# First stage: each token tile rooted, scaled and turned as it lands, into eight banks

### What is the reference?

```python
h = x * rsqrt(mean(x * x, -1) + 1e-6) * norm      # rms_norm
dx = token_shift(h) - h                           # the token before, less this one
x_r, x_w, x_k, x_v, x_a, x_g = (h + dx * mu[i] for i in range(6))
k = x_k @ w_in[:, 1024:2048]
w_lo = tanh(x_w @ w_in[:, 4096:4160]);  a_lo = x_a @ w_in[:, 4160:4224]
...
```

### What does the change do?

ACT now squares all four token tiles, and takes the root of each right behind its squares. DVE takes each reciprocal and scales that tile, the last one in two halves. PE transposes tile t as soon as it is scaled, its eight channel tiles into eight banks (channel tile c in bank (c + 3) % 8); each bank is full with the last token tile. The turn of the banks is then set so that "low" and all behind it get the banks that they have now. In "low", the HT matmuls of a step wait for the copy of their channel tile, the DX matmuls for the difference, and the first DX matmul for the scaled weights. ACT's rounding of the mix and DVE's mix and split each come one channel tile later in their loops, and ACT issues the fetch of the rest of the constants behind all four squares, not behind two.

```diff
--- before.py
+++ after.py
@@ -350,7 +350,7 @@
         out_stored = [sem(f"out_stored{i}") for i in range(4)]
         act_steps, dve_steps, pool_steps = sem("act_steps"), sem("dve_steps"), sem("pool_steps")
         k_inverse, k_spread = sem("k_inverse"), sem("k_spread")
-        x_summed, x_rooted, dx_ready, low_scaled = [sem(n) for n in ("x_summed", "x_rooted", "dx_ready", "low_scaled")]
+        x_rooted, dx_ready, low_scaled = [sem(n) for n in ("x_rooted", "dx_ready", "low_scaled")]
         x_squared, x_scaled, mixed = sem("x_squared"), sem("x_scaled"), sem("mixed")
         k_scaled, k_squared = sem("k_scaled"), sem("k_squared")
         csum_ready, decays_ready, kmod_ready, rk_ready, kappa_ready, bonus_done = [
@@ -539,19 +539,27 @@
 
 
             pe.wait_ge(consts_here, 32)
-            pe.wait_ge(x_scaled, NT)
-            for c in range(KT):
-                o = next_bank(("hT", c))
-                for t in range(NT):
-                    last = nc.tensor.transpose(o[:, t * P:(t + 1) * P], V[:, t, c * P:(c + 1) * P], ident)
-                full(last, ("hT", c))
+            turned_h = [out_bank(("hT", c), (c + 3) % 8) for c in range(KT)]
+            turn[0] = 2
+            for t in range(NT):
+                pe.wait_ge(x_scaled, t + 1)
+                for c in range(KT):
+                    if t == NT - 1 and c == KT // 2:
+                        pe.wait_ge(x_scaled, NT + 1)
+                    last = nc.tensor.transpose(turned_h[c][:, t * P:(t + 1) * P], V[:, t, c * P:(c + 1) * P], ident)
+                    if t == NT - 1:
+                        full(last, ("hT", c))
 
             w = weights()
             o = next_bank("low")
-            pe.wait_ge(low_scaled, 2)
             for k in range(KT):
-                pe.wait_ge(dx_ready, k + 1)
                 for wk, x in ((w, HT[:, k, 1:T + 1]), (WMU, DX[:, k, :])):
+                    if wk is w:
+                        stored(pe, ("hT", k))
+                    else:
+                        pe.wait_ge(dx_ready, k + 1)
+                    if wk is WMU and k == 0:
+                        pe.wait_ge(low_scaled, 2)
                     for m in range(2):
                         last = mm(o[side[m], :], wk[:, k, 64 * m:64 * m + 64], x, start=(k == 0 and wk is w),
                                   stop=(k == KT - 1 and wk is WMU), skip_group_check=True)
@@ -1236,19 +1244,14 @@
             act.dma_start(VECS, vecs).then_inc(consts_here, 16)
             act.wait_ge(dve_steps, 1)
             A(CST[:, 7:8], CST[:, 6:7], ACT.Sqrt)
-            for t in (0, 2):
+            for t in range(NT):
                 act.wait_ge(x_here[t], 16)
-                own.did(A(XI[0][:, 2 * t:2 * t + 2, :], V[:, t, :].rearrange("p (a b) -> p a b", a=2), ACT.Square,
+                own.own(A(XI[0][:, 2 * t:2 * t + 2, :], V[:, t, :].rearrange("p (a b) -> p a b", a=2), ACT.Square,
                           accum_out=ssq[:, t:t + 1]))
+                if t == 0:
+                    act.wait_ge(consts_here, 32)
+                A(rstd[:, t:t + 1], ssq[:, t:t + 1], ACT.Sqrt, bias=eps, scale=1.0 / D).then_inc(x_squared, 1)
             act.dma_start(CON[:, first:], consts[:, first:]).then_inc(consts_rest, 16)
-            act.wait_ge(consts_here, 32)
-            act.wait_ge(x_summed, 2)
-            own.wait()
-            A(rstd, ssq, ACT.Sqrt, bias=eps, scale=1.0 / D).then_inc(x_squared, 1)
-            act.wait_ge(x_rooted, 1)
-            for t in (2, 3):
-                act.wait_ge(x_here[t], 16)
-                A(V[:, t, :], V[:, t, :], ACT.Copy, scale=rstd[:, t:t + 1]).then_inc(x_scaled, 1)
             act.wait_ge(vectors_ready, 1)
 
             def copy_h(c):
@@ -1265,13 +1268,13 @@
                 act.wait_ge(mix_rough, KT * nth_split[m] + c + 1)
                 A(XHI[m][c][:, :], MIXES[m][:, c, :], ACT.Copy).then_inc(mix_rounded, 1)
 
-            for c in range(KT + 2):
+            for c in range(KT + 3):
                 if c < KT:
                     copy_h(c)
                 if c == 3:
                     round_weights(0)
-                if c >= 2:
-                    round_mix(2, c - 2)
+                if c >= 3:
+                    round_mix(2, c - 3)
             round_weights(1)
             o = arrived(act, "low")
             A(SILT[:, 0:16], VECS[:, VEC["c"]:VEC["c"] + 16], ACT.Tanh, scale=0.5).then_inc(c_tanh, 1)
@@ -1616,21 +1619,18 @@
             own.did(nc.vector.memset(CST, 0.0))
             own.did(nc.vector.memset(SILC, 0.0))
             own.did(nc.vector.memset(HT[:, :, 0:1], 0.0))
-            for t in (1, 3):
-                dve.wait_ge(x_here[t], 16)
-                x2 = V[:, t, :].rearrange("p (a b) -> p a b", a=2)
-                nc.vector.tensor_tensor_reduce(out=XI[1][:, 2 * t:2 * t + 2, :], in0=x2, in1=x2, scale=1.0, scalar=0.0,
-                                               op0=MUL, op1=ADD, accum_out=ssq[:, t:t + 1]).then_inc(x_summed, 1)
             dve.wait_ge(consts_here, 32)
             own.did(TS(HVEC, VECS[:, VEC["w0"]:VEC["w0"] + 2 * KT], 0.5, None, MUL))
             own.did(TS(HKA, VECS[:, VEC["k_a"]:VEC["k_a"] + KT], 0.5, None, MUL))
             TS(NKA, VECS[:, VEC["k_a"]:VEC["k_a"] + KT], -0.5, 1.0, MUL, ADD).then_inc(vectors_ready, 1)
-            dve.wait_ge(x_squared, 1)
-            nc.vector.reciprocal(rstd, rstd).then_inc(x_rooted, 1)
-            dve.wait_ge(x_rooted, 1)
-            for t in (0, 1):
-                dve.wait_ge(x_here[t], 16)
-                TS(V[:, t, :], V[:, t, :], rstd[:, t:t + 1], None, MUL).then_inc(x_scaled, 1)
+            for t in range(NT):
+                dve.wait_ge(x_squared, t + 1)
+                r = rstd[:, t:t + 1]
+                nc.vector.reciprocal(r, r).then_inc(x_rooted, 1)
+                dve.wait_ge(x_rooted, t + 1)
+                for h in range(1 + t // (NT - 1)):
+                    at = slice(0, D) if t < NT - 1 else slice(512 * h, 512 * h + 512)
+                    TS(V[:, t, at], V[:, t, at], r, None, MUL).then_inc(x_scaled, 1)
 
             def mix(m, c):
 
@@ -1643,15 +1643,15 @@
                 TT(XLO[m][c][:, :], MIXES[m][:, c, :], XHI[m][c][:, :].bitcast(f32), SUB).then_inc(mixed, 1)
 
             own.wait()
-            for c in range(KT + 2):
+            for c in range(KT + 3):
                 if c < KT:
                     stored(dve, ("hT", c))
                     TT(DX[:, c, :], HT[:, c, 0:T], HT[:, c, 1:T + 1], SUB).then_inc(dx_ready, 1)
-                if 1 <= c <= KT:
-                    dve.wait_ge(dx_ready, c)
-                    mix(2, c - 1)
-                if c >= 2:
-                    split_mix(2, c - 2)
+                if 2 <= c < KT + 2:
+                    dve.wait_ge(dx_ready, c - 1)
+                    mix(2, c - 2)
+                if c >= 3:
+                    split_mix(2, c - 3)
             dve.wait_ge(consts_rest, 16)
             dve.wait_ge(c_tanh, 1)
             own.own(TS(SILT[:, 16:32], SILT[:, 0:16], 0.5, 0.5, MUL, ADD))
```

### What did one profiled run look like?

One profiled execution on the slowest core, in us unless ns is written; L12 is line 12 of the kernel. 1 busy time (PEld: TensorE's weight loads), 2 busy tenths in 40 slices (PEclk: granted clock), 3 DMA queues, 4 the chain that ended last, 5 costly groups with the idle time before them and its releaser, 6 DMA issues.

```text
span 771.5 us, 17645 instructions
## 1 busy us (share of the span) xinstructions
PE 727.2 (94%) x7606; PEld 591.9 (77%) x7606; DVE 445.3 (58%) x801; ACT 305.6 (40%) x644; POOL 173.7 (23%) x132
## 2 busy tenths in 40 slices
PE   2999999999999988887899999999999999999997
PEld 2488888777878767766788888877877777776897
DVE  4862533777899534356754414759645666754711
ACT  5633534566542122233442456333224353424300
POOL 1254431000134422324311002910000000004651
PEclk9999999999999989999999999999999999999999
DMA  8133224223365873560006036022301111123131
GB/s 259 28 99 92 82 82 139 80 83 72 79 142 127 179 224 116 172 213 5 4 3 218 1 110 167 17 82 83 110 27 55 55 56 44 41 100 105 56 110 55
DMA packets 116765, 72.83 MB, mean 94 GB/s; under 512 B 26832, under 2 KB 114128, under 8 KB 116688
## 3 DMA queue, kind: packets, MB, share of 16 engines
q1 hardware_dynamic: 98496, 65.12, 28.4%
q10 hardware_dynamic: 18192, 6.58, 3.5%
HBM read 64.35 MB, written 7.34 MB: 93 GB/s over the span
## 4 chain that ended last, share of the span: by engine, by line
PE 83%; DVE 9%; issue 4%; DMA 2%; ACT 1%; POOLq 0%; POOL 0%; SPq 0%; ACTq 0%; DVEq 0%
PE bank L537 19%; PE bank L1011 9%; PE bank L531 6%; PE bank L533 6%; PE bank L532 6%; DVE arena L1697 3%; PE bank L1052 2%; PE bank L1035 2%; PE bank L650 2%; PE bank L556 2%; PE bank L789 2%; PE bank L1145 2%; PE bank L1147 1%; PE bank L1146 1%; PE bank L1025 1%
## 5 line engine op out<-in xcount | busy, mean ns | idle before, releaser
L537 PE MATMUL bank<-arena 128*128 128x256 f32 x736 | 165.0, 381 | 0.0
L537 PEld LDWEIGHTS bank<-arena 128*128 128x128 f32 x736 | 137.9, 190 | 24.9 <-issue 7.0
L2082 POOL TENSOR_TENSOR w_lo<-arena,w_hi 128x1024 fp32r<-128x1024 f32 x24 | 59.6, 2484 | 179.7 <-ACT w_hi L1262 179.7
L1262 ACT ACTIVATE w_hi<-arena 128x1024 fp32r<-128x1024 f32 x44 | 46.4, 1056 | 86.0 <-DMA arena<-w_in 84.7
L531 PE MATMUL bank<-x_hi,w_hi 128*128 128x512 f32 x192 | 77.1, 402 | 0.0
L533 PE MATMUL bank<-x_hi,w_lo 128*128 128x512 f32 x192 | 75.9, 396 | 0.0
L532 PE MATMUL bank<-x_lo,w_hi 128*128 128x512 f32 x192 | 75.7, 394 | 0.0
L2178 POOL COPY arena<-arena 128x512 f32<-128x512 f32 x4 | 2.5, 616 | 188.6 <-DVE arena L1989 188.6
L531 PEld LDWEIGHTS bank<-x_hi,w_hi 128*128 128x128 f32 x192 | 36.5, 190 | 9.1 <-issue 1.3
L533 PEld LDWEIGHTS bank<-x_hi,w_lo 128*128 128x128 f32 x192 | 36.3, 189 | 8.3
L532 PEld LDWEIGHTS bank<-x_lo,w_hi 128*128 128x128 f32 x192 | 36.5, 190 | 8.0
(11 more groups left out here) (268 smaller groups left out, 1588.8 us busy)
## 6 DMA issues: line engine op xcount, KB each, us to landing
arena<-w_in SPq DMA_DIRECT2D x45, 512.0 KB, 3.8
arena<-w_ada SPq DMA_DIRECT2D x12, 1024.0 KB, 6.5
arena<-w_in SPq DMA_DIRECT2D x8, 1024.0 KB, 5.4
arena<-w_out SPq DMA_DIRECT2D x8, 1024.0 KB, 5.4
lt_dram<-arena ACTq DMA_DIRECT2D x16, 256.0 KB, 2.3
arena<-x SPq DMA_DIRECT2D x4, 512.0 KB, 5.7
arena<-x SPq DMA_DIRECT2D x1, 2048.0 KB, 7.6
out<-arena SPq DMA_DIRECT2D x8, 256.0 KB, 2.3
```

Of the source, the lines that this page charges most:

```text
L537: last = mm(o, lhs(k), rhs(k), start=(k == 0), stop=(k == n - 1))
L1262: A(WHI[n % 3][:, :], WR[n % 3][:, 0:1024], ACT.Copy).then_inc(weights_rounded, 1)
L2082: TT(WLO[n % 3][:, :], WR[n % 3][:, 0:1024], WHI[n % 3][:, :].bitcast(f32), SUB)\
```

### How long did it take before?

| what | value |
|---|---|
| median of 3 runs | 772.67 us (769.84 to 773.59) |
| the profiled execution's own time | 773.34 us |
| its span in the trace | 771.5 us |
| PE busy | 727.2 us, 94% of the span |
| DVE / ACT / POOL busy | 58% / 40% / 23% |
| chain that ended last, by engine | PE 83%, DVE 9%, issue 4%, DMA 2%, ACT 1% |
| PE busy in the 40 slices of 19.3 us | 2 tenths in the first, 8 or 9 in all but the last (7) |

### What did the forecast say?

It took the head's unhidden chain of waits as the bound: PE's transposes end 5.4 us earlier, about 5.1 us winnable (2.1 plus 3.0 slack), trimmed to 4.7 us: 772.67 to 768.0 us, range 765.5 to 771.5 us.

### Faster or slower?

About level: a run takes 0.35% less time than it did.

The changed kernel takes 770.86 us (median of 12 runs, 768.19 to 775.54), the kernel before 773.81 us in the 12 runs beside it (769.84 to 778.35). The ratio is 0.9965, with a 95% interval of 0.9949 to 0.9981: about 2.7 us faster, between 1.5 and 3.9 us. The profiled execution took 770.27 us, with a span of 768.5 us; before, 773.34 and 771.5 us.

What follows compares the result with a forecast made beforehand.

Steps and rivals of the forecast that it cites:

- The main cause of the gain: Head, before the low product: of 5.76 us of transposes in the chain of waits, only the last tile's eight stay.
- The last root comes no earlier: Head: the last token tile's root gains nothing, since its squares start when it lands at 9.46 us either way.
- The slow early transposes: Head, PE: 0.21 us each, three tiles in about 4.5 to 5 us, almost back to back from near 8 to 12.5 us.
- The last tile's scaling: Head: scaling of two whole tiles, 2.21 us, leaves the path; half a tile, about 0.55 us, stays.
- the end of the transposes: Head, PE: transposes end near 14.0 us, 5.4 us earlier than 19.43 us.
- The tight place behind it: Second k weight's low part: DVE's chain only about 2.1 us earlier, plus 3.0 us of slack, so about 5.1 us winnable.
- what PE starts earlier there should stay won: From the low product's end at 33.3 us PE runs without a hole, so its earlier start is kept.

### Why was the prediction half right?

The forecast was 4.7 us less, the measured gain is 2.7 us (0.35%, interval 0.19 to 0.51%). A repeat of both kernels gave 0.38%. The changed kernel and the kernel before were each traced in two executions; leads are against the first trace of the kernel before.

**The main cause of the gain was named rightly.** Three of four token tiles are now transposed before the last one is scaled, and the low product, which everything behind hangs on, starts at 14.32 and 14.48 us in the two traces instead of 19.36. In the first trace the chain holds 0.66 us of transposes instead of 5.76. With the tile-by-tile roots alone the kernel took 774.77 us and with the tile-by-tile transposes alone 775.73 us, against 774.5 and 774.2 us for the kernel before beside them: the gain needs both halves.

**The last root comes no earlier, but not for the reason given.** The forecast said that its squares start when the tile lands. It ended at 11.09 us (11.08 before), but the last tile's squares start at 9.62 us because ScalarE gets to them only then: from 6.68 us it squares and roots without a pause, after a wait for the constant vectors until 6.60 us. That the two times agree is luck.

**The slow early transposes.** The forecast took 4.5 to 5 us for three tiles, almost back to back from near 8 us. In the first trace they took 4.25 us from 8.11 us, 0.21 us each until the record of 2.4 GHz begins at 11.08 us and 0.11 us behind it. In the second the record begins at 13.58 us, and all 32 ran in one piece of 6.41 us from 7.98 us.

**The last tile's scaling was mis-sized.** The forecast left half a tile, 0.55 us, on the path; the two halves took 2.36 us, from 11.32 us, and 2.13 us in the second trace. GpSimd scales the low-rank weights in the same time (11.16 to 13.39 us in the first trace), in two instructions, and each half ended 0.3 us behind one of them, in both traces. With the head held back by twenty squares, when GpSimd is idle, the two halves took 0.88 us. The 2.21 us that the forecast divided held this wait already: of its two whole tiles the first took 0.75 us and the second, beside GpSimd, 1.54 us. The Trainium skill (SBUF — State Buffer, section "SBUF: two separate sides") says that GpSimd and some VectorE operations share a pair of ports by an exclusive lock, held for a whole instruction. The trace agrees in that each half waits out one of GpSimd's instructions. In the first trace TensorE stood still for 0.53 us before its last four transposes, in the second it never waited. The forecast had the end of the transposes at 14.0 us; it was 14.39 us in both, in the first with a longer scaling and faster transposes than reckoned, which offset each other.

**The tight place behind it was named rightly.** The forecast saw that VectorE's chain moves by about 2 us only and that the low part of the second k weight would then be wanted as soon as it is there. The chain starts at 13.77 us instead of 15.65 in the first trace, and the low part was ready just in time. In the second it starts at 14.45 us, as the first channel tile is full later; TensorE waited for GpSimd and lost 0.70 us of its lead. The reason for the small move is the new order: the first channel tile is full only when the last token tile is transposed, so VectorE's chain now starts about with the low product (0.55 and 0.03 us ahead of it), where it started 3.7 us ahead before. The two kernels held back by more squares and the one with the transposes alone lose 0.69 to 0.74 us at this place too. At the third block of k the lead is 4.83 and 4.18 us: up to here about the forecast's 4.7 us were there.

**The step that failed is "what PE starts earlier there should stay won".** A shift of the head does pass on in full: with the changed kernel's head held back by five and by twenty extra squares, the low products start 15.45 us apart and the times are 15.6 us apart, uncertain by some 2 us. But the tile-by-tile transposes carry an extra cost behind the low product, for which the forecast took off nothing past the tight place. Against the kernel before, the changed kernel starts its low product 5.0 and 4.9 us earlier and gains 2.7 and 2.9 us; held back by five and by twenty squares it starts 0.7 and 16.1 us later and takes 2.5 and 18.1 us more; with the transposes alone it starts 1.7 us earlier and takes 1.7 us more. Each time 1.8 to 3.4 us are lost. With the tile-by-tile roots alone it starts 0.8 us later and takes 0.2 us less, so nothing is lost. Each of these times is uncertain by 1 to 2 us and each start is that of one execution, but all five runs with the new transposes show the loss.

Three places of delay were found. The low part of the second k weight costs 0.21 us of the lead in one trace and 0.70 us in the other. One wait of TensorE in the scan (the stage of many small matmuls), for which the profile names no engine, is 1.86 us where it was 1.48 us. In the attention stage TensorE waits 0.3 us longer for VectorE; this one goes with the roots, as the kernel with the roots alone shows it and the one with the transposes alone does not. Together that is 0.9 to 1.4 us, of 4.9 us ahead at the low product.

**What stays open.** The two traces of the changed kernel end 3.07 and 4.23 us ahead, and the medians are 2.5 to 3.0 us apart, so about 1 us of the loss has no place in the traces. The scan as a whole took no longer in the second trace of the changed kernel (141.7 us, and 142.2 and 141.9 before), so it is not shown that its 0.4 us reaches the end. The kernel with the transposes alone lost more than its delays of this kind explain. In one execution a stretch at 1.2 GHz in the scan, 328.5 to 335.3 us, went with about 3 us of the lead, and 1.8 us came back in the waits behind it. That is not the cause of the difference: the repeat had 6 us less at that clock, no more than the kernel before beside it, and gained 2.9 us. Nor is it settled why the two delays far behind the change are there. The matmuls, their operands and their order are the same; ahead of them, TensorE's program has two semaphore instructions more, 397 for 395. The kernel with the roots alone has 395 again, and its wait in the scan is 1.68 us, so that count alone does not explain it.

### What carries over to other kernels?

Where a stage has to wait for the last of several tiles, count the last tile's work as its path, unless the consumer is busy without a gap from the first tile on, as TensorE was in the second trace; both the producer and the consumer must go tile by tile, as either alone brought nothing here. Price a piece of work beside the engine that runs next to it: the last tile's two halves took 2.36 us beside GpSimd and 0.88 us without it. Ask of the stage behind which engine's chain moves less than the one that is sped up: in the second trace VectorE's moved by 1.2 us where TensorE's moved by 4.9, and that cost the next 0.7 us. When a change moves an early stage by a few us, expect fixed changes of some tenths elsewhere, and pair two traces of each kernel record by record before one place is read as the cause.

### What did the runs show of the hardware?

At one place of the scan TensorE stands still for 1.48 to 1.86 us with no engine to wait for. The wait is the same to 0.01 us in two executions of one kernel and differs between kernels whose programs differ only far ahead of it; some other such waits in the scan differ from execution to execution. The instruction fetch may have a part in it. The queue of the changed kernel's page that carries instructions:

```profile
q8 instruction: 61, 1.00, 0.5%
```

That is 61 packets for 1.00 MB, 16 KB each; in the scan one comes about every 4 us. In the trace of the kernel before, one of them began at 330.2 us and took 1.03 us, which is just ahead of the matmuls at 332.64 us, and in the second trace of the changed kernel one began at 325.5 us and took 1.11 us, ahead of those at 328.29 us. The Trainium skill (Runtime: NRT & Kernel Launch, section "Instruction fetch mechanics") says that an engine's instruction memory is refilled in blocks of 16 KiB and that this is mostly hidden. The trace agrees on the size of the block. That the wait is such a refill was not tested, and with a packet every 4 us the nearness in time shows little.

The granted clock in the scan also differs from execution to execution: the time at 1.2 GHz, from the mean granted clock, was 18.9 us in one set of 12 executions of the changed kernel and 13.0 us in the next. Over 140 executions one us of it went with 0.21 us more time, less than the half us that a busy TensorE would lose at half the clock. TensorE's waits may be why: in the second trace it was busy for 56.38 of the 66 us from 260 to 326 us. That was not tested. At the head the record of 2.4 GHz begins while TensorE has run nothing but the fp32 transposes, at 11.08 us (first transpose at 8.11 us) in one trace of the changed kernel and at 13.58 us (first at 7.98 us) in the other; the transposes come every 0.21 us ahead of it and every 0.11 us behind it.
